# Four norms split from PSUM by two engines, last table blocks by bank, and three rearranged stretches in the second block

### What does this kernel compute?

```python
# first block
h = rms_norm(x, g_norm1) * (1.0 + scale1) + shift1          # norm n1
z = h @ w_in                                                 # then attention and pooling
x = x + gate1 * mixed
h2 = rms_norm(x, g_norm2) * (1.0 + scale2) + shift2          # norm n2
x = x + gate2 * peer_ffn(h2, w_peer_q, subkeys, peer_u, peer_v)   # two tables of 16384 x 1024
# second block
h = rms_norm_2(x, norm1_g)                                   # norm n3
proj = h @ w_in
(rx, rgate, q, kc, vc, ks, vs, kw, vw, nsa_g, mg_rnn, mg_attn) = jnp.split(proj, splits, axis=-1)
hr = rg_lru(causal_dwconv(rx, ...), ...)
# nsa: g = sigmoid(nsa_g); q, ks, kw normed by head; keys and values compressed:
blocks = kv[:, pos] + pe[None, None, :, None, :]             # windows of 32 tokens plus a position term
blocks = blocks.transpose(0, 3, 1, 2, 4).reshape(bsz, g, nc, CMP_LEN * hd)
return jax.nn.gelu(blocks @ w1) @ w2
x = x + (sigmoid(mg_rnn) * y_rnn + sigmoid(mg_attn) * y_attn) @ w_out
up = causal_dwconv(rms_norm_2(x, norm2_g) @ w_up, ...)       # norm n4
x = x + (jax.nn.gelu(gate) * val) @ w_down
```

### What was edited?

1. Norms: ScalarE squares X in half rows as each half is added, loads its square-root table ahead, and scales one of the two row tiles. For each bank of the transposes ScalarE writes the high part and VectorE the low part (n3 and n4 straight from PSUM; n1 and n2, which have a shift, through an SBUF copy that VectorE makes), and the first matmuls wait by bank. Results before and after a norm use the other four banks.
2. The last two blocks of table v are multiplied bank by bank, and each bank is added to X when it is done. The last quarters of the last projection are treated alike, with the store in four pieces.
3. The 48 gate columns no longer have matmuls of their own: they join the last two groups of r as rows 96 to 119, and four small transposes turn them. The first eight groups of r use eight banks.
4. The squares for the norms of q, ks and kw are taken as their blocks are done, ahead of block z5's end, and the sigmoid of the gates is moved behind the others.
5. In the compression the position term becomes a fifth group of columns beside the four of keys or values, in place of matmuls of its own.

```diff
+        CT2 = take(2, KV + 1, S)
...
+        NORMS = ("n1", "n2", "n3", "n4")
+        HALVES = {"n1": ((0, 0), (0, 1), (1, 0), (1, 1)), "n2": ((0, 0), (1, 0), (0, 1), (1, 1)),
+                  "n3": ((0, 0), (0, 1), (1, 0), (1, 1)), "n4": ((0, 0), (1, 0), (0, 1), (1, 1))}
+
+        def nth_norm(tag, each, n):
+
+            return each * NORMS.index(tag) + n
 
...
+        def r_bank(i):
+
+            return 4 + i if i < 4 else i % 4
+
+        def ffn_bank(f):
+
+            return 4 * ((f + 1) % 2)
 
...
-            sp_.wait_ge(sem("result_ready"), 4)
-            sp_.dma_start(out.rearrange("(t p) d -> p t d", p=P), X[:, :, :]).then_inc(sem("x_moved"), 16)
-            sp_.wait_ge(sem("x_moved"), 16)
+            for t in range(T):
+                for half in range(2):
+                    sp_.wait_ge(sem("result_ready"), 2 * t + half + 1)
+                    cs = slice(half * NB, (half + 1) * NB)
+                    sp_.dma_start(out[t * P:(t + 1) * P, cs], X[:, t, cs]).then_inc(sem("x_moved"), 16)
...
+                if not bank_done:
+                    return
+                pair = (QUARTERS - 2, QUARTERS - 1)
+                for h in pair:
+                    wait_quarter(name, h)
+                outs = [(t, o) for t in range(T) for o in range(inner // NB)]
+                for t, o in outs:
+                    for h in pair:
+                        for i in range(per):
+                            c = c0 + per * h + i
+                            ins = product(pe, PS[:, bank(t, o), :], src[0:rows, c, t * P:(t + 1) * P],
+                                          slot(name, h, inner)[0:rows, i, o * NB:(o + 1) * NB], start=False,
+                                          stop=last and h == pair[1] and i == per - 1)
+                        if (t, o) == outs[-1]:
+                            free_slot(name, h, ins)
+                    if (t, o) != outs[-1]:
+                        ins.then_inc(sem(bank_done), 1)
+
+            def feature_major(name, q, width, place, norm=None):
 
                 wait_split(pe, quarter_no(name, q))
                 w = slot(name, q, P)
                 for c in range(KC):
+                    if norm:
+                        pe.wait_ge(sem("norm_split"), nth_norm(norm, KC // 2, c // 2 + 1))
                     ins = product(pe, place, w[:, c, 0:width], hT[:, c, :], start=(c == 0), stop=(c == KC - 1))
...
-            transposes("n1", XN1, "n1_scaled", T)
+            transposes("n1", XN1, "norm_scaled", nth_norm("n1", T, T))
             for i in range(Z1B):
-                if i == 0:
-                    pe.wait_ge(sem("n1_split"), 2)
                 if i >= 2:
                     pe.wait_ge(sem("z_kept"), 2 * (i - 1))
-                token_major(f"in{i}", hT, lambda t, o, i=i: (2 * i + t) % 4)
...
-            with pe.Fori(0, NK // 4 - 1) as r:
+            with pe.Fori(0, NK // 4 - 2) as r:
                 for k in range(4, 8):
                     peer_v(k, r)
-
-
-            transposes("n3", XN2, "n3_scaled", T)
-            pe.wait_ge(sem("n3_split"), 2)
+            for m in (NK - 4, NK - 3):
+                peer_v(m)
+            pair = (NK - 2, NK - 1)
+            for m in pair:
+                wait_split(pe, QUARTERS * AT["v0"] + m)
+            pe.wait_ge(sem("weights_split"), NK)
+            for t in range(T):
+                for half in range(2):
+                    for m in pair:
+                        b = QUARTERS * AT["v0"] + m
+                        last = product(pe, PS[:, 4 + 2 * t + half, :], staged[:, m % 4, t * P:(t + 1) * P],
+                                       parts(b)[:, half * NB:(half + 1) * NB], start=False, stop=False,
+                                       skip_group_check=True)
+                        if t and half:
+                            last.then_inc(multiplied[b % RING], 1)
+                    if not (t and half):
+                        last.then_inc(sem("v_done"), 1)
+
+
+            transposes("n3", XN2, "norm_scaled", nth_norm("n3", T, T))
...
-                if 4 <= i < RB + 4:
+                if 8 <= i < RB + 4:
                     pe.wait_ge(sem("conv_done"), i - 3)
                 elif i >= RB + 4:
                     pe.wait_ge(sem("r_kept"), i - RB - 3)
-                ins = feature_major(name, q, RW, PS[0:RW, i % 4, 0:S])
-                k = i - (2 * RB - 2)
-                if k == 0:
+                width = RW if i < 2 * RB - 2 else GATE_ROWS.stop
+                free_slot(name, q, feature_major(name, q, width, PS[0:width, r_bank(i), 0:S],
+                                                 norm="n3" if i == 0 else None))
+
+            def z2(i):
+                if i == 0:
                     pe.wait_ge(sem("rgate_kept"), 2 * RB)
-                if k >= 0:
-                    w = slot(name, q, P)
-                    for t in range(T):
-                        for c in range(KC):
-                            ins = product(pe, PS[:, 7, t * HD + k * GATES // 2:t * HD + (k + 1) * GATES // 2],
-                                          hT[:, c, t * P:(t + 1) * P], w[:, c, RW:RW + GATES // 2],
-                                          start=(c == 0), stop=(c == KC - 1))
-                free_slot(name, q, ins)
-
-            def z2(i):
-                if i == 1:
-                    pe.wait_ge(sem("r_kept"), RB + T)
                 elif i >= 2:
                     pe.wait_ge(sem("z2_kept"), 2 * (i - 1))
                 token_major(f"z{i}", hT, lambda t, o: 4 + (2 * i + t) % 4)
 
             for i in range(6):
                 z2(i)
+                if i == 1:
+                    pe.wait_ge(sem("gates_kept"), 2)
+                    pe.wait_ge(sem("r_kept"), RB)
+                    for t in range(T):
+                        for k in range(2):
+                            last = pe.transpose(PS[:, 2, (2 * t + k) * 32:(2 * t + k) * 32 + GATES // 2],
+                                                GATE_IN[GATE_ROWS, k, t * P:(t + 1) * P],
+                                                ident[GATE_ROWS, GATE_ROWS])
+                    last.then_inc(sem("gates_turned"), 1)
+            pe.wait_ge(sem("gates_kept"), 3)
...
-                    pe.matmul(PS[:, kv, 0:KV * NCMP], w[:, l % (CLEN // 4), :],
-                              CT2[:, KV * kv:KV * (kv + 1), 2 * l:2 * l + CSTEP * (NCMP - 1) + 1:CSTEP],
-                              start=(l == 0), stop=(l == CLEN // 2 - 1))
-                for l in ls:
-                    last = pe.matmul(PS[:, 2 + kv, 0:1], w[:, l % (CLEN // 4), :],
-                                     col("pek" if kv == 0 else "pev", l), start=(l == 0), stop=(l == CLEN // 2 - 1))
+                    last = pe.matmul(PS[:, kv, 0:(KV + 1) * NCMP], w[:, l % (CLEN // 4), :],
+                                     CT2[:, kv, :, 2 * l:2 * l + CSTEP * (NCMP - 1) + 1:CSTEP],
+                                     start=(l == 0), stop=(l == CLEN // 2 - 1))
...
-                token_major(f"dn{i}", down_slot(i), lambda t, o: 2 * t + o, per=1, first=(i == 0), last=(i == 5),
-                            inner=D)
+                token_major(f"dn{i}", down_slot(i), lambda t, o: 4 + 2 * t + o, per=1, first=(i == 0), last=(i == 5),
+                            inner=D, bank_done="down_done" if i == 5 else None)
...
-            def sumsq(tag, XN, ready=None, n=0):
-                if ready:
-                    act.wait_ge(sem(ready), n)
-                for t in range(T):
-                    act.activation(XN[:, t, :], X[:, t, :], ACT.Square,
-                                   accum_out=tiny[:, t:t + 1]).then_inc(sem(f"{tag}_sumsq"), 1)
-                act.wait_ge(sem(f"{tag}_meansq"), 1)
-                act.activation(tiny[:, 4:4 + T], tiny[:, 2:2 + T], ACT.Sqrt).then_inc(sem(f"{tag}_root"), 1)
+            def sumsq(tag, XN, ready=None):
+
+                act.activation(tiny[:, 12:13], ones[:, 0:1], ACT.Sqrt)
+                for n, (t, half) in enumerate(HALVES[tag]):
+                    if ready:
+                        act.wait_ge(sem(ready), n + 1)
+                    cs = slice(half * NB, (half + 1) * NB)
+                    act.activation(XN[:, t, cs], X[:, t, cs], ACT.Square,
+                                   accum_out=tiny[:, 8 + 2 * t + half:9 + 2 * t + half]).then_inc(sem("norm_sumsq"), 1)
+                act.wait_ge(sem("norm_meansq"), nth_norm(tag, 1, 1))
+                act.activation(tiny[:, 4:4 + T], tiny[:, 2:2 + T], ACT.Sqrt).then_inc(sem("norm_root"), 1)
+                act.wait_ge(sem("norm_inverse"), nth_norm(tag, 1, 1))
+                act.activation(XN[:, 0, :], X[:, 0, :], ACT.Copy, scale=tiny[:, 6:7]).then_inc(sem("norm_scaled"), 1)
+
+            def split_high(tag, scale=None):
+
+                for c in range(0, KC, 2):
+                    if scale:
+                        act.wait_ge(sem("turned"), turned_by(tag, c // 2 + 1))
```

(195 more changed lines are left out.)

30 lines of the change are left out of this document (14 added, 16 removed).

### What does the profiler show before the change?

The page is one execution under the profiler, slowest core; times in us unless marked ns, Lnnn a source line. Parts: engine busy times, 40 slices in busy tenths (PEclk is TensorE's granted clock), DMA queues, the critical chain, the costliest instruction groups (busy, mean ns, idle before and its releaser), DMA issues.

```text
span 1863.3 us, 27808 instructions
## 1 busy us (share of the span) xinstructions
PE 1649.7 (89%) x10051; PEld 1421.6 (76%) x10051; DVE 1164.4 (62%) x1676; ACT 834.7 (45%) x1413; POOL 1150.3 (62%) x482
## 2 busy tenths in 40 slices
PE   2676587799999999999999997799979989869998
PEld 2555334799999999978888886799868855469986
DVE  6677612299957777778888886645434274158760
ACT  1334201455557666645554443366544443044442
POOL 0657401489996666678888885656854700058886
PEclk9999678899999999999999999798988999989999
DMA  7575123255454434345555554344432501335553
GB/s 259 213 249 196 58 89 124 91 181 175 171 183 145 140 137 147 137 154 193 193 191 191 192 192 141 125 162 155 161 133 102 181 23 46 124 125 182 186 185 126
DMA packets 78967, 286.95 MB, mean 154 GB/s; under 512 B 8737, under 2 KB 9249, under 8 KB 78754
## 3 DMA queue, kind: packets, MB, share of 16 engines
q1 hardware_dynamic: 78160, 283.51, 43.8%
q10 hardware_dynamic: 722, 2.27, 0.3%
HBM read 284.70 MB, written 1.05 MB: 153 GB/s over the span
## 4 chain that ended last, share of the span: by engine, by line
PE 77%; DVE 11%; POOL 3%; ACT 3%; DMA 3%; issue 2%; ACTq 0%; SPq 0%; DVEq 0%; POOLq 0%
PE PS L341 21%; PE PS L342 20%; PE PS L343 20%; PE PS L339 6%; POOL low L1730 3%; DMA ring<-in_stream 2%; DVE region L1299 2%; PE PS L663 2%; PE PS L662 1%; PE PS L443 1%; DVE hTl L1206 1%; DVE hTh L1205 1%; PE PS L710 1%; ACT region L892 1%; PE PS L506 1%
## 5 line engine op out<-in xcount | busy, mean ns | idle before, releaser
L1730 POOL TENSOR_TENSOR low<-ring,high 128x1024 fp32r<-128x1024 f32 x448 | 1108.5, 2484 | 695.9 <-ACT high L844 695.4
L844 ACT ACTIVATE high<-ring 128x1024 fp32r<-128x1024 f32 x448 | 471.8, 1058 | 509.1 <-PE PS L343 414.9
L341 PE MATMUL PS<-hTh,high 128*128 128x256 f32 (+1 forms) x1728 | 495.9, 287 | 32.8 <-DVE hTl L1206 28.2
L342 PE MATMUL PS<-hTl,high 128*128 128x256 f32 (+1 forms) x1728 | 491.9, 285 | 0.0
L343 PE MATMUL PS<-hTh,low 128*128 128x256 f32 (+1 forms) x1728 | 491.4, 284 | 0.0
L341 PE MATMUL PS<-high,hTh 128*128 128x512 f32 (+1 forms) x928 | 365.7, 394 | 34.2 <-POOL low L1730 19.2
L342 PE MATMUL PS<-low,hTh 128*128 128x512 f32 (+1 forms) x928 | 362.1, 390 | 0.0
L343 PE MATMUL PS<-high,hTl 128*128 128x512 f32 (+1 forms) x928 | 361.8, 390 | 0.0
L341 PEld LDWEIGHTS PS<-hTh,high 128*128 128x128 f32 (+1 forms) x1728 | 324.4, 188 | 34.9 <-DVE hTl L1206 29.3
L1514 DVE TENSOR_TENSOR hTl<-region,hTh 128x256 fp32r<-128x256 f32 x128 | 289.2, 2260 | 56.5 <-ACT hTh L1027 56.5
L342 PEld LDWEIGHTS PS<-hTl,high 128*128 128x128 f32 (+1 forms) x1728 | 324.4, 188 | 0.1
(11 more groups left out here) (275 smaller groups left out, 1719.9 us busy)
## 6 DMA issues: line engine op xcount, KB each, us to landing
ring<-in_stream SPq DMA_DIRECT2D x536, 512.0 KB, 3.2
X<-in_x SPq DMA_DIRECT2D x1, 1024.0 KB, 5.0
region<-in_band ACTq DMA_DIRECT2D x1, 1024.0 KB
result<-X SPq DMA_DIRECT2D x1, 1024.0 KB, 4.0
region<-in_skeys ACTq DMA_DIRECT2D x1, 512.0 KB
region<-in_consts ACTq DMA_DIRECT2D x1, 352.0 KB, 2.9
region<-in_wpool ACTq DMA_DIRECT2D x1, 256.0 KB
cols<-in_cols SPq DMA_DIRECT2D x1, 228.0 KB, 5.1
```

Source lines behind the costliest of these rows:

```text
L341: pe.matmul(out_, sh, mh, start=start, stop=False, **kw)
L342: pe.matmul(out_, sh, ml, start=False, stop=False, **kw)
L844: act.activation(high[:, b % RING, :], ring[:, b % RING, :], ACT.Copy).then_inc(rounded[b % RING], 1)
L1730: pool.tensor_tensor(low[:, b % RING, :], ring[:, b % RING, :], high[:, b % RING, :].bitcast(F32), ALU.subtract).then_inc(left[b % RING], 1)
```

### What were the times without the change?

| what | value |
|---|---|
| median of 3 executions | 1860.54 us (1855.5 to 1861.64) |
| profiled execution, its time / span of its trace | 1865.07 us / 1863.3 us |
| TensorE matmul busy | 1649.7 us (89%) |
| VectorE, GpSimd, ScalarE busy | 1164.4, 1150.3, 834.7 us |
| mean granted TensorE clock | 0.944 of full speed |
| chain that ended last | PE 77%, DVE 11%, POOL 3%, ACT 3%, DMA 3% |

### Faster or slower?

The edit saved 4.2% of the run time.

The changed kernel takes 1778.14 us in the median of three executions (1776.79 to 1785.66) against 1860.54 us before: 0.9575 of the time, with a 95% interval of 0.9526 to 0.9624. On another chip five more executions had a median of 1783.24 us (1780.65 to 1790.90), a ratio of 0.9583 [0.9559, 0.9607].

A forecast was written before the change was run, and what follows sets the result against it. TensorE was taken to bound the kernel nearly everywhere (busy 89% of the span). Savings of 86.5 us less 8 given back took 1860.5 us to 1782 us, range 1766 to 1806.

The forecast's parts named there:

- Norms: Transposes at n1 to n4: TensorE's idle time before and after them shrinks, 46 us saved in all.
- n1: First block's first norm: same steps as at n3, but the stream of weights takes part back, 5 us saved.
- Position term: Compression: 64 matmuls of one column, 12.4 us, are dropped, 11 us saved.
- Store in four pieces and last adds: Kernel's end: the store in pieces and the last adds save 2.5 us.
- the wait for the normed q: Second block: 13.0 us shrinks to some 3, squares and reduction running beside block z5, 10 us saved.
- the gates: Second block's projection: 96 matmuls of 24 columns, about 0.2 us each on the wall, join others, 17 us saved.
- Given back: GpSimd loses the gaps it used to get ahead of TensorE, 8 us lost.
- the forecast's strongest rival: GpSimd and VectorE slow each other: 140 quarters at 3.6 us, not 2.8, about 1894 us; slower given 0.02.

### Why the prediction held, and which step of it missed

The time forecast was 1782 us, and 1778.14 and 1783.24 us were measured. The main cause is what it named first: TensorE's idle time at the four norms (n1 and n2 in the first block, n3 and n4 in the second). With the norms and the end of table v, just ahead of n3, put back as they were (but for the choice of banks), and nothing else, the kernel took 1824.90 us, 42 to 47 us of the some 80 gained. With the split of a norm's output bank by bank alone put back it took 1810.66 us, so that the split is 27 to 33 us and the shorter chain ahead of the transposes with the table's end the other 14. The compression and the store were not put back by themselves; their sizes are read from one trace before and one after. That the sum came so near is in part luck: the wait for q gave 7.5 us less than forecast, and the last point of the list tells what made up for it.

- **Norms (46 us forecast).** Forecast were 5 at n1, 10 at n2, 19 at n3 and 12 at n4. The traces give 5.1 us up to the end of the first block's w_out, which holds n1, 8.8 at n2, 20.0 at n3 and 12.4 at n4, 46.3 us in all. At n2, n3 and n4 TensorE begins the next projection right behind the transposes, since each bank's low part is ready while the next banks are turned.
- **n1 (5 us of the 46).** The 5.1 us are not shown to be its gain, since five traces with the same code took from 304.6 to 313.9 us up to there. TensorE's first matmul behind n1 started 2.6 us earlier. It now waits for weights that ScalarE rounds after its part of the norm. Timeline of the changed kernel there (start us, us, engine, instruction):

```profile
52.28 3.88 ACT L902 ACTIVATE high<-ring 128x1024 fp32r<-128x1024 f32 x4
53.40 4.67 POOL L1845 TENSOR_TENSOR low<-ring,high 128x1024 fp32r<-128x1024 f32 x2 [52.97 <-ACT high L902]
...
55.80 0.79 PE L343 MATMUL PS<-high,hTh 128*128 128x512 f32 x1 [8.81 <-POOL low L1845]
```

- **Position term (11 us forecast for dropping the 64 matmuls of one column in the compression, 11.1 measured).** The compression itself became 14 us shorter, more than the 12.4 us that these matmuls took, as the granted clock in it was 1.00 instead of 0.61; 3 us came back as a wait of 1.5 us for the weights of the next block and a start of it at a clock of 0.50. Before, the clock fell 5 us into the compression, which went on for another 17.5 us; that the 75 columns would have held it for longer than the 8.5 us that they took is not shown.
- **Store in four pieces and last adds (2.5 us forecast, 3.8 measured).** The store of 1024 KB landed 4.0 us after its issue; the pieces of 256 KB land after 2.0 us, by the lists of DMA issues in the two profiles.
- **The step that missed: the wait for the normed q (the queries of the second block's attention), to shrink by 10 us and measured 2.5 us shorter, and with it the gates as a gain of their own.** For the gate columns 17 us were forecast (96 matmuls at the 0.2 us named for each would be 19), and the second half of the projection that feeds the recurrence, which held them, became 15.5 us shorter. The squares for q's norm were taken early, as planned, but they were not what came last any more. In the kernel before, the 96 matmuls of 24 columns left GpSimd without weight quarters to split, and VectorE's recurrence ran beside a GpSimd that was busy for 7.8 of 22 us. Without them GpSimd was busy 68.3 of the 69 us from 1251 to 1320 us, and so was VectorE (68.8 us). Windows, the first of the kernel before and the others of the changed one (span, then busy us of PE, PEld, DVE, ACT and POOL):

```profile
1281.00:1303.00 22.00, 22.00 (x153) 22.00 (x151) 20.63 (x18) 6.32 (x8) 7.78 (x3) 0.76 0.30 105
...
1236.00:1251.00 15.00, 15.00 (x129) 14.91 (x128) 5.88 (x3) 13.36 (x21) 12.92 (x6) 1.00 0.58 196
1251.00:1320.00 69.00, 67.48 (x291) 52.75 (x289) 68.76 (x25) 38.76 (x48) 68.29 (x24) 1.00 0.53 177
```

A scan of 84 x 256 (the recurrence runs as 16 of them) took 2.82 us in the median there, and 0.67 us before. The chain that ended last shows how that reaches q:

```profile
1299.91 8.34 DVE region L1671 x3
1308.27 2.18 DVE region L1675
...
1311.44 10.10 DVE region L1675 x3
1321.56 3.36 DVE region L1680
...
1330.79 2.81 PE PS L464 x12
```

L1671 is a scan, L1675 the product with the gate branch, L1680 the reduction of q's squares, L464 the transposes of q. The reduction stands behind the recurrence in VectorE's program: ScalarE's squares were done at 1310.39 us, and the reduction started at 1321.56, right behind the last product. Two changes to the kernel show that this is the cause. With the gate columns put back to matmuls of their own the scans took 0.66 us and the wait for q was 2.9 us; the kernel took 1788.96 us in one run and 1779.66 in another, against 1778.14 and 1783.24 us for the changed kernel. With the four products of L1675 left out, the wait was 4.1 us and the kernel took 1773.36 us. So of the 15.5 us that TensorE no longer spends there, 7.7 us are waited for on VectorE instead (10.6 against 2.9 us), and over the whole stretch from that half of the projection to the end of the compression the traces with the gate columns put back are only 2 to 6 us longer. The totals do not resolve this.
- **Given back (8 us forecast, as GpSimd has no gaps left in which to get ahead).** The six blocks of the second block's projection ahead of the wait for q (z0 to z5) lost 2.1 us and the three from there on (to z8) 2.3 us, the second no more than that stretch differs between traces of the same code (42.8 to 47.7 us). TensorE's wait for GpSimd's low parts grew by 10.8 us, of which 8.8 are the one wait at n1. A quarter took GpSimd 2.50 us in the mean of the whole run (2.48 before) and 3.0 us beside the recurrence (1251 to 1320 us), so that the forecast's strongest rival, 3.6 us for each quarter of the second block's projections, did not come about. So about 3.6 of the 8 us were not given back, against 7.5 us missed at q and 1.5 at the gates. The rest was made up by 1.3 us at the store and 4.7 us in stretches for which nothing had been forecast.

The Trainium skill, page "SBUF — State Buffer", section "Who interferes with whom", states that a VectorE instruction with two inputs from SBUF contends with a GpSimd instruction that reads SBUF, and one with a single SBUF input outside the two-port modes does not. The trace agrees: a product of two SBUF operands of 84 x 1024 took 1.22 us in the kernel before and 3.3 us beside GpSimd in the changed one, while the convolution's step with one operand in PSUM and one in SBUF (beside a column of factors) stayed at 0.48 us with GpSimd busy 31.1 of 42 us (1150 to 1192 us).

### What carries over to other kernels?

A split or a copy between two runs of matmuls can be done bank by bank, by two engines in turn, with the matmuls waiting for each part: here that was worth 27 to 33 us over four norms. Before TensorE's work is cut at one place, look at what the idle helpers did there: if GpSimd's pause was VectorE's free run, half of the gain or more can come back as a wait a few blocks later. It suggests itself to put work that a later norm needs ahead of a long chain in VectorE's program that nothing waits for yet; no run here tried that.

### What did the runs show that was not expected?

- A tensor-tensor scan of 84 x 256 takes 0.66 us when GpSimd is idle at its start and 2.82 us when one of GpSimd's subtractions is running then, without exception in 48 scans of three traces; a product of 84 x 1024 goes from 1.22 to 3.3 us. The forecast had reckoned such a loss by GpSimd's pace (two quarters that took 7.18 us), and it came on VectorE's side.
- TensorE busy without a gap on narrow matmuls was granted its lower clock (0.50, 1.2 GHz) for part of the time: 0.61 in the mean of 23 us with 60 columns and one column in turn, and 0.64 in that of 13 us around the 24-column ones put back. In 8 us of 75 columns it was 1.00, but the block right behind them began at 0.50.
- Executions of one kernel on one chip differed by up to 10 us (1780.65 to 1790.90), so that a difference of 4 us is read from a stretch of the traces and not from the totals.
